# Two expert pairs gathered at once in FP32R, the second product in halves, and a smaller neighbourhood attention, in a two-layer mixer and expert trunk

**Trace summary.** The page is one execution under the profiler, slowest core; times in us unless marked ns, Lnnn a source line. Parts: engine busy times, 40 slices in busy tenths (PEclk is TensorE's granted clock), DMA queues, the critical chain, the costliest instruction groups (busy, mean ns, idle before and its releaser), DMA issues.

```text
span 1127.5 us, 17047 instructions
## 1 busy us (share of the span) xinstructions
PE 1092.5 (97%) x6839; PEld 780.0 (69%) x6839; DVE 553.2 (49%) x1016; ACT 371.4 (33%) x710; POOL 111.7 (10%) x93
## 2 busy tenths in 40 slices
PE   5999999999999999999999999999999999999997
PEld 5988889999964444444569988899999744444443
DVE  4486876444563333332264778674435533333333
ACT  5465554323431111111154655633234411111112
POOL 2142230010000000000023322210100000000000
PEclk9999999999999999999999999999999999999999
DMA  9894333337669999999768542343376789999991
GB/s 307 236 343 150 133 130 113 112 113 262 284 277 397 428 430 426 427 426 428 286 204 262 169 150 93 136 147 112 101 252 262 320 344 428 428 428 425 427 428 54
DMA packets 80270, 306.60 MB, mean 272 GB/s; under 512 B 20560, under 2 KB 30880, under 8 KB 67392
## 3 DMA queue, kind: packets, MB, share of 16 engines
q1 hardware_dynamic: 78624, 303.31, 69.1%
q0 software_dynamic: 992, 1.16, 0.6%
q10 hardware_dynamic: 576, 1.05, 0.3%
HBM read 304.87 MB, written 2.95 MB: 273 GB/s over the span
## 4 chain that ended last, share of the span: by engine, by line
PE 87%; DVE 6%; ACT 3%; issue 2%; DMA 1%; SPq 0%; DVEq 0%; ACTq 0%
PE bank L718 29%; PE bank L965 20%; PE bank L993 10%; PE bank L941 6%; PE bank L871 6%; PE bank L892 3%; PE bank L802 2%; PE bank L1007 1%; PE bank L897 1%; PE bank L962 1%; PE bank L1009 1%; DMA ring<-in_w_in 1%; ACT w_hi L1103 1%; DVE sm L1457 1%; PE bank L773 1%
## 5 line engine op out<-in xcount | busy, mean ns | idle before, releaser
L1378 DVE TENSOR_TENSOR w_lo<-ring,w_hi 128x1024 fp32r<-128x1024 f32 x148 | 185.6, 1271 | 173.9 <-ACT w_hi L1103 173.1
L718 PE MATMUL bank<-xn_hi,w_hi 128*128 128x256 f32 x832 | 210.9, 291 | 3.7 <-ACT w_hi L1103 3.3
L1103 ACT ACTIVATE w_hi<-ring 128x1024 fp32r<-128x1024 f32 x148 | 154.0, 1055 | 159.6 <-PE bank L718 145.8
L718 PE MATMUL bank<-xn_lo,w_hi 128*128 128x256 f32 x832 | 205.5, 284 | 0.0
L965 PE MATMUL bank<-ring,zone_p 128*64 128x512 f32 x640 | 183.6, 594 | 0.0
L718 PEld LDWEIGHTS bank<-xn_hi,w_hi 128*128 128x128 f32 x832 | 160.2, 193 | 10.0 <-ACT w_hi L1103 3.7
L718 PEld LDWEIGHTS bank<-xn_lo,w_hi 128*128 128x128 f32 x832 | 160.6, 193 | 0.2
L965 PE MATMUL bank<-early,zone_p 128*64 128x512 f32 x384 | 126.8, 594 | 1.6 <-DVE zone_p L1625 1.6
L965 PEld LDWEIGHTS bank<-ring,zone_p 128*64 128x64 f32 x640 | 57.2, 137 | 89.3 <-issue 89.3
L718 PE MATMUL bank<-xn_hi,w_lo 128*128 128x256 f32 x832 | 117.5, 284 | 0.0
L718 PEld LDWEIGHTS bank<-xn_hi,w_lo 128*128 128x128 f32 x832 | 108.1, 193 | 0.0
(11 more groups left out here) (239 smaller groups left out, 1539.9 us busy)
## 6 DMA issues: line engine op xcount, KB each, us to landing
ring<-in_w SPq DMA_DIRECT2D x62, 2048.0 KB, 18.5
early<-in_w SPq DMA_DIRECT2D x37, 2048.0 KB, 18.2
ring<-in_w_in SPq DMA_DIRECT2D x32, 2048.0 KB, 8.7
ring<-in_w_o SPq DMA_DIRECT2D x8, 1024.0 KB, 8.2
ring<-in_w_pa SPq DMA_DIRECT2D x2, 2048.0 KB, 7.8
ring<-in_w_pb SPq DMA_DIRECT2D x2, 2048.0 KB, 7.7
zone_b<-copies SPq DMA_DIRECT2D x48, 64.0 KB, 2.9
ring<-in_w_pc SPq DMA_DIRECT2D x2, 1024.0 KB, 4.9
```

The lines of the kernel that those rows point to most:

```text
L718: last = pe.matmul(o, lhs, rhs, start=(first and k == ks[0] and w is w_h and x_ is xn_hi3), stop=(done and low == 1 and k == ks[-1]))
L1103: nc.scalar.activation(part_of(w_hi, n, half), weights_of(n, half), ACT.Copy).then_inc(S["hi_s"], 1)
L1378: V.tensor_tensor(part_of(w_lo, n, half), weights_of(n, half), part_of(w_hi, n, half).bitcast(F32), ALU.subtract).then_inc(S["lo_v"], 1)
```

**Old kernel.**

| | before |
|---|---|
| median of 3 runs | 1131.4 us (1129.03 to 1133.41) |
| profiled execution | 1129.7 us, span 1127.5 us |
| TensorE busy | 1092.5 us (97%), granted clock 0.999 |
| VectorE / ScalarE / GpSimd busy | 553.2 / 371.4 / 111.7 us |
| chain that ended last, TensorE's share | 87% (projection L718 29%, w1 and w3 products L965 20%, w2 product L993 10%, gather L941 6%) |
| DMA | 306.60 MB, mean 272 GB/s |
| first weight tile on the chain | 12.86 us, from 2.63 us on |

**Computes.**

```python
def hierarchical_moe(xn, wg, bg, we, be, w1, w3, w2):
    ...
    eid = g_sel[:, None] * EXPERTS_PER_GROUP + top_i
    combine = jnp.sum(jax.nn.one_hot(eid, N_EXPERTS, dtype=jnp.float32) * top_w[..., None], axis=1)
    for e in range(N_EXPERTS):
        h = jax.nn.silu(xf @ w1[e]) * (xf @ w3[e])
        out = out + combine[:, e:e + 1] * (h @ w2[e])

for l in range(DEPTH):
    h = h + hybrid_mixer(rmsnorm(h, norm_mix[l]), ...)      # branches A, B, C, gates, output projection
    h = h + hierarchical_moe(rmsnorm(h, norm_ffn[l]), ...)
return rmsnorm(h, norm_final)
```

**Modification.** The rows are no longer normalised before the gather: the raw `h` is split into two FP32R parts (high by ScalarE, low by GpSimd, one quarter at a time), and four experts are gathered at once, in four steps, in every second unit. The 1/rms of each gathered token is gathered too, by one-column matmuls, and goes into the sigmoid and the products of the gating. The w3 product is made in two column halves in two banks, and gating, transposes and evictions follow in halves.

```diff
-                def gather(g, b, free=None):
+                def gather(g, step, free=None):
...
+                    if step >= 2:
+                        pe.wait_ge(S["m_xgT_v"], g * 4 + step - 1)
...
+                    for c in (2 * step, 2 * step + 1):
+                        for part in range(2):
+                            for tt in range(TT):
+                                last = pe.matmul(bank[step % 2][:, (c % 2) * T:(c % 2) * T + T],
+                                                 xh_parts[part][:, tt, c * P:c * P + P], sel[tt][:, :],
+                                                 start=(part == 0 and tt == 0), stop=(part == 1 and tt == TT - 1))
+                    last.then_inc(S["m_xt"], 1)
+
+                def gather_scales():
+
+                    for pair in range(2):
                         for tt in range(TT):
-                            last = pe.matmul(bank[b][:, (c % 4) * P:(c % 4) * P + P], xh3[:, tt, c * P:c * P + P],
-                                             sel[:, tt, :], start=(tt == 0), stop=(tt == TT - 1))
-                    last.then_inc(S["m_xt"], 1)
+                            last = pe.matmul(bank[3][:, T + pair:T + pair + 1], sel[tt][:, pair * P:pair * P + P].bitcast(F32),
+                                             rstd[:, tt:tt + 1], start=(tt == 0), stop=(tt == TT - 1))
+                    last.then_inc(S["m_rs"], 1)
...
+                    if which == 1 and u is not None:
+                        for part in range(2):
+                            for k in range(KD):
+                                for i in range(2):
+                                    at = (2 * (u % 2) + i) * CAP
+                                    cols = w[i][:, k, :].rearrange("p (d f) -> p d f", f=KF)[:, :, 2 * part:2 * part + 2]
+                                    last = pe.matmul(bank[5 + 2 * part][i * CAP:i * CAP + CAP, 0:T],
+                                                     xgT[k // 4][:, k % 4, at:at + CAP], cols,
+                                                     start=(k == 0), stop=(k == KD - 1))
...
-                    gather(r + l + 1, 0, free)
-                    turn_hidden(r, u == 0)
-                    gather(r + l + 1, 1, free)
+                    if gathers:
+                        pe.wait_ge(S["m_y_v"], r * 2)
+                        for step in range(2):
+                            gather(pe.snap(groups), step, free)
+                    turn_hidden(r, u, gathers)
+                    if gathers:
+                        for step in range(2, 4):
+                            gather(pe.snap(groups), step)
+                        pe.reg_add(groups, groups, 1)
                     expert_out(r, u)
```

```diff
                         if u is None:
-                            last = pe.matmul(o[:, :], xgT[:, k, :], w[0][:, k, :], start=(k == 0), stop=(k == KD - 1))
+                            for i in range(2):
+                                part = w[0][:, k, :].rearrange("p (d f) -> p d f", f=KF)[:, :, 2 * i:2 * i + 2]
+                                last = pe.matmul(o[i * CAP:i * CAP + CAP, 0:T], tokens[:, i * CAP:i * CAP + CAP], part,
+                                                 start=(k == 0), stop=(k == KD - 1))
```

```diff
+                        def block_scores(tile):
+
+                            for m in range(2):
+                                rows = slice(m * DH, m * DH + DH)
+                                pe.matmul(bank[2 + m][:, P:A_KEYS], q_of["A"][rows, tile, DH:3 * DH],
+                                          k_of["A"][rows, tile, :], start=True, stop=True)
+                            for hp, b in enumerate((0, 3)):
+                                for m in range(2):
+                                    rows = slice(m * DH, m * DH + DH)
+                                    last = pe.matmul(bank[2 + m][hp * DH:hp * DH + DH, 0:P],
+                                                     q_of["A"][rows, tile, b * DH:b * DH + DH],
+                                                     k_of["A"][rows, tile, hp * P:hp * P + P], start=True, stop=True)
```

```diff
+                    for half, signal in enumerate((S["first_in"], landed[0])):
+                        cols = slice(T * half, T * half + T)
+                        sp.dma_start(ring_view(0, KD, 512)[:, :, cols],
+                                     w_in[0, :, cols].rearrange("(k p) n -> p k n", p=P)).then_inc(signal, 16)
...
+            for n in range(4):
+                store_rows(sp, n, (2, 3))
```

More of the change, by code:

```diff
@@ L427, in part_of, with row_of, store_rows @@
             return parts[:, at:at + 1024].rearrange("p (k n) -> p k n", k=halves(n)[0])
+        x_rows, out_rows = (z[0].rearrange("(r c q) d -> c r q d", c=TT, q=GRID_W // TT) for z in (x, out))
+        def row_of(r):
+            return slice(r * GRID_W // TT, (r + 1) * GRID_W // TT)
+        def store_rows(queue, n, rows):
+            dh, tt = n // 2, n % 2
+            cols = slice(dh * 512, dh * 512 + 512)
+            queue.wait_ge(S["final_v"], n + 1)
+            for r in rows:
+                queue.dma_start(out_rows[tt, r, :, cols], xh3[row_of(r), tt, cols]).then_inc(S["out_done"], 16)
         block = ctx.enter_context(nc.Block())
@@ L464, in bias_loads, with load_blocks @@
             def bias_loads(l, pair):
[L469 to L477, removed]
+                def load_blocks(b, hh, heads, tile, tiles):
+                    at = (l * A_HEADS + 2 * pair + hh) * TABLE + 7 * TABLE_C + 15 + tile * GRID_W // TT - Q_COLS * b
+                    src = copies[:, bass.ds(at, (heads - 1) * TABLE + (tiles - 1) * GRID_W // TT + P)]
+                    src = bass.AP(tensor=src.tensor, offset=src.offset,
+                                  ap=[[DEPTH * A_HEADS * TABLE + 63, ROWS * Q_COLS], [TABLE, heads],
+                                      [GRID_W // TT, tiles], [1, P]])
+                    p0 = 64 if b >= 2 else 0
+                    cols = slice(0, P) if tiles == 1 else slice(P, A_KEYS)
+                    dst = biasA[pair][p0:p0 + 64, hh:hh + heads, cols].rearrange("p h (c k) -> p h c k", k=P)
+                    sp.dma_start(dst, src).then_inc(S["bias_in"], 16)
+                for b in (0, 3):
+                    load_blocks(b, 0, 2, b // 2, 1)
+                for b in (1, 2):
+                    for hh in range(2):
+                        load_blocks(b, hh, 1, 0, 2)
             w1_r = w1.rearrange("l e (p k) f -> (l e) p (k f)", p=P)
@@ L670, in _ @@
             for l in range(DEPTH):
+                if l == 0:
+                    for _ in range(3):
+                        pe.matmul(bank[6][:, 0:T], ident, cf[:, 0:T], start=True, stop=True)
                 turn_x(l)
@@ L798, in _ @@
                                 pe.wait_ge(S["turn_v"], l * N_TURN + no - (0 if n == 0 and part == 0 else 1))
+                            if br == "A":
+                                for at in range(0, A_KEYS, P):
+                                    last = pe.transpose(o[:, at:at + P], probA[:, slot_p, at:at + P], ident)
+                                last.then_inc(S["turn_pe"], 1)
+                                continue
                             for kt in range(TT):
@@ L963, in hidden, with turn_hidden @@
                         else:
                             for i in range(2):
[L965 removed]
+                                at = (2 * (u % 2) + i) * CAP
+                                last = pe.matmul(o[i * CAP:i * CAP + CAP, :], tokens[:, at:at + CAP],
                                                  w[i][:, k, :], start=(k == 0), stop=(k == KD - 1))
                     last.then_inc(S["m_h"], 1)
[L969 to L975 removed]
+                def turn_hidden(r, u, gathers):
+                    n = l * PAIRS + (u or 0) + 1
+                    if u == 0:
+                        pe.wait_ge(S["m_rs_s"], pe.snap(groups))
+                    else:
+                        pe.wait_ge(S["m_add_v"], pe.snap(put) * 4 + 2)
+                    if u is None:
+                        pe.wait_ge(S["m_hid_v"], r + 1)
+                        for f in range(2):
+                            last = pe.transpose(bank[2][:, f * P:f * P + P], hid[:, f * P:f * P + P], ident)
+                        last.then_inc(S["m_ht"], 1)
+                    else:
+                        pe.wait_ge(S["m_hid_part"], n)
+                        for f in range(2):
+                            last = pe.transpose(bank[2][:, f * P:f * P + P], hid[:, f * P:f * P + P], ident)
+                        last.then_inc(S["m_ht_part"], 1)
@@ L979, in turn_hidden @@
                     last.then_inc(S["m_st"], 1)
+                    if gathers:
+                        gather_scales()
+                    if u is not None:
+                        pe.wait_ge(S["m_hid_v"], r + 1)
+                        for f in range(2, 4):
+                            last = pe.transpose(bank[4][:, (f - 2) * P:(f - 2) * P + P], hid[:, f * P:f * P + P], ident)
```

(73 more changed lines are left out.)

351 lines of the change are left out of this document (223 added, 128 removed).

**Effect.** Change in run time: -1.2%.

The kernel went from 1132.4 us (median of 4 runs, 1129.03 to 1133.41) to 1118.5 us (median of 4, 1117.58 to 1118.93): ratio 0.9881, 95% interval 0.9858 to 0.9904. It is 13.9 us faster; the forecast was about 35 us. The profiled executions have spans of 1127.5 and 1115.7 us, 11.8 us apart.

What follows compares the result with a forecast made beforehand. TensorE was taken to bound the kernel, in the expert stage too, with the weight stream barely keeping up. Terms 18 + 10 + 6 + 2.5 = 36.5 us off 1131.4 gave 1096, taken as 1097 us, range 1084 to 1112.

Steps and rivals of the forecast that it cites:

- the halved overflow unit: Overflow unit: its products (14.2 us for the two first, 7.0 us for the last) are halved, minus 10 us.
- branch A: Branch A: loses a quarter to a third of scores (9.1 us), values and transposes, an estimated 6 us.
- TensorE bounds the expert stage, and the weight stream is close behind: Expert stage: two experts keep TensorE busy for 27.37 us; their weights alone need 29.4 us, covered by nine tiles loaded ahead.
- The net saving on TensorE: Expert stage: cheaper gathers less added scale matmuls save TensorE some 25 us, 11 to 12 per layer.
- The gathers: Expert stage: from 19 gathers at 3.98 us each (75.6 us) to 11 at about 3.6 us (40 us).
- The scales: Expert stage: one-column scale matmuls add 0.94 us to each gather, 10 us in all.
- unit 0 frees its tiles earlier: Start of the expert stage: tiles freed earlier give the weight stream about 3 us more.
- The stream lets through about 9 us per layer: Expert stage: the weight stream's slack plus earlier freed tiles let through about 9 us per layer, 18 us.
- The forecast's slack of 7 us: First layer: the weight stream runs empty about 7 us before the last second product begins.
- The earlier first weights: Kernel start: the first weight half arrives about 2.5 us sooner.
- The strongest opposite case: Second product: 256-column strided pieces no faster than 512-column ones, 7.0 us more in 16 units, about 1209 us; slower: 0.03.

**Why the time came out at 1118.5 us and not at 1097 us.**

**The main cause of the 13.9 us is the halved overflow unit.** Put alone into the kernel before, it takes the time from 1130.0 to 1121.0 us; taken out of the changed kernel, with all else kept, it takes 1118.5 up to 1128.2 us. In the trace the stretch from layer 0's last ordinary w2 product to the end of the put-back went from 29.7 to 21.2 us. Only layer 0 has an overflow unit. The forecast gave it 10 us: the mechanism was right and the size nearly. All the other parts together are worth 3.0 us: that is what the kernel with everything but the halved overflow unit gained.

**Where the forecast was too high.** Its terms add up to 36.5 us (which gives 1094.9 us, not the 1096 us written there), and the two profiled spans differ by 11.8 us. Of the 24.7 us between them, 14.7 us lie in the expert stages (18 us forecast, 3.3 us found), 1.5 us in the overflow unit, 2.3 us in branch A, 2.0 us at the start, and 4.2 us are costs that were not forecast.

**TensorE bounds the expert stage, and the weight stream is close behind: right.** TensorE had no idle time in a unit before (27.37 us), and it still takes 175.5 us from the first freed place (the moment from which weight tiles can be loaded again) to the w1 product of unit 7, the last, when only half of the bytes of layer 1's later tiles are loaded, against 176.6 us with all of them.

**The net saving on TensorE, "11 to 12 us per layer": this is the step that failed.** It was 5.4 us per layer: two steady units went from 54.7 to 53.4 us, and a layer has four such pairs. By the forecast's own prices such two units should have saved 3.4 us (its 25 us in all are 12.8 us a layer, a little more than the 11 to 12 us it went on with). Term by term, for two units:

- The gathers went from 7.5 to 4.1 us, where 8.0 and 3.6 us were entered. The 8.0 us came from dividing a group's busy time by its gathers, 3.98 us each; from start to start a gather took 3.77 us. The 3.6 us had been scaled from 512-column FP32R matmuls at 0.23 us; here 16 of 256 columns take 2.0 us, 0.12 us each and 0.1 us more for the first two of a half.
- The scales cost 0.8 us, as forecast (0.94 us).
- The w3 product in halves costs 7.4 us instead of 7.0 us, 0.8 us for two units. It had been entered at nothing, without a reason.
- Transposes with their waits went from 0.66 to 1.2 us in an even unit and 0.6 us in an odd one, without the scales: about 0.5 us more, also entered at nothing.

So -3.4 + 0.8 + 0.8 + 0.5 = -1.3 us.

**The start of each expert stage lost 1.7 us, where the forecast counted 3 us for it because unit 0 frees its tiles earlier.** Unit 0 is 2.8 us shorter (22.4 instead of 25.2 us), but its first place comes free 1.7 us later after the start of the gather, and from there on the DMA engines are busy all the time (share 1.00), so that the later places bring the stream nothing. From the start of the first gather to unit 0's w1 product it is 6.3 us instead of 4.6 us. A part is work: the scales. A part is order: VectorE evicts the gathered rows behind a chain of small gate operations, and TensorE waits 1.2 us for a bank. With the evictions put ahead of the chain it took 4.9 us in both layers.

**"The stream lets through about 9 us per layer": right that there is such a limit, too generous.** From the first freed place to unit 7's w1 product it was 182.5 us before with no wait for tiles, and is 177.0 and 176.6 us after with a wait at the end of it. With 16 matmuls less in each gather and the stream unchanged it was 175.9 us and the waits around the last units grew to 6.1 us and more. So the stream allowed about 6 us there, and TensorE's own sum by itself would have used 7. Both limits were near one another, and lightening the stream in layer 1 gave only 2.0 us over the stage. The forecast's slack of 7 us was read at the last w2 product, for layer 0 (its tile landed at 534.3 us, the product began at 541.4 us). At unit 7's w1 product, two tile pairs earlier, it was 6.2 us (514.7 and 520.95 us), and in layer 1 it was 5.8 and 4.9 us.

The stream runs at 427 to 430 GB/s for nearly 200 us. The Trainium skill, DMA: Bandwidth & Descriptors, "Where 436 GB/s comes from", puts the fabric's ceiling at 435 GB/s, and the trace agrees with that; the same section says that for HBM to SBUF the HBM side, about 358 GB/s, binds, and here the measured 428 GB/s, with one core running, decides against it.

**Branch A, forecast 6 us: 3.7 us.** Its scores keep TensorE busy for 5.6 + 3.6 us instead of 9.1 us: the outer blocks, 64 queries by 128 keys, cost what they saved. The value products are busy for 5.3 + 3.2 us instead of 8.7 us, and the group with the transposes went from 160 records and 23.5 us to 144 records and 21.7 us.

**The earlier first weights, forecast 2.5 us: 0.5 us.** The first projection matmul starts at 18.41 us, 1.8 us later than before (16.62 us), because not the weights but x is now last. The first half tile landed at 12.5 us, 3.0 us before the whole tile of the old kernel, but x at 8.6 us instead of 6.3 us, and its chain (squares, normalisation, transposes, split) begins only then. From 2 to 10 us the DMA engines moved 260 GB/s, before 349 GB/s, with x now in eight pieces of 32 partitions; how much of that is the pieces was not tested. The half-loaded weights and later units win this back, and 0.5 us more.

**Costs that were not forecast:** ScalarE now writes the high part of the rows between the quarters of the output projection and evicts the turned rows for the logits later, 0.9 us in each layer. Behind the last w2 product 0.9 us were lost. In the profiled execution TensorE ran 3.4 us at the lower of its two clock levels (1.2 GHz) during layer 0's output projection, about 1.5 us lost.

**The strongest opposite case did not come:** strided pieces of 256 columns run at nearly full rate, 7.4 us a w3 product and not 14. And dropping the halves was slower: 1123.1 us, with each unit without a gather 1.2 us longer.

**What to carry to other kernels.**

Price a matmul by one of the same moving width, not by columns scaled from a wider one; take the old cost from start to start and not from busy times that overlap; and enter pieces that "only cut" an instruction in two. When a stage has two limits that lie close (here 175.5 us of TensorE and 176.6 us of stream), work out the second at every consumer, not only at the last one, before crediting a saving. A rare unit that runs fully exposed, at half use of the array, can be worth more than a trimmed step of all regular units: 9 us against 3.

**What was not expected of the hardware.**

Stretches of 3.4 us at the lower clock level (1.2 GHz) appear in the traces of all seven changed kernels, 18 in all, and not in that of the kernel before (stretches after the last w2 product left out). They come at a few places. Seven begin 0.5 to 1.3 us after the start of an output projection, behind an idle time of 1.9 us; six within 1 us of the last logits matmul; three around the first projection matmuls (16.4 to 19.0 us); two, of which one is 6.8 us long, in a layer's first gather with half of its matmuls left out. Here is one of the first kind, in the kernel after, at 290.6 us (columns: start and end, length, busy time and number of instructions of TensorE, its weight loads, VectorE, ScalarE and GpSimd, then the granted clock, the DMA share and GB/s):

```profile
290.00:320.00 30.00, 29.13 (x234) 28.81 (x232) 10.05 (x12) 15.38 (x31) 4.94 (x4) 0.94 0.97 393
```

And here is one behind the logits and one at the output projection of layer 1, in the kernel with the halved overflow unit alone:

```profile
320.00:330.00 10.00, 9.48 (x53) 5.47 (x52) 8.11 (x44) 6.58 (x6) 0.00 (x0) 0.83 0.85 356
840.00:860.00 20.00, 18.15 (x133) 17.61 (x132) 10.09 (x13) 7.25 (x9) 0.00 (x0) 0.91 0.62 247
```

The same places also pass without it, as the output projection of layer 1 does in the kernel after. Each stretch costs up to 1.7 us, an estimate. In the runs of the kernel before, those at a mean granted clock of 0.998 or 0.999 had spans of 1127.0 to 1128.0 us and those at 0.994 to 0.996 had 1128.5 to 1131.6 us; but three at 0.997 lay anywhere from 1126.9 to 1131.5 us, so the clock is a part of the spread and not all of it. What decides whether a stretch comes stays open.

Halving the work of a matmul in the array does not halve its time when the moving columns stay as many. In branch A 32 records of 64 rows, 128 stationary and 256 moving columns were replaced by 64 records of 64 x 64 with 128 moving columns: half of the multiplications, the same 8192 moving columns in all. Eight of the new ones take 0.38 us, and four of the old ones took 0.43 us (1.06 us for eight, less 0.63 us for the first four). The overflow unit shows the other side: there the two halves went side by side into the array, with half of the moving columns for its first two products, which were busy for 7.6 us instead of 14.2 us with this part of the change alone.
